# Three expert groups finished during the blocks of the fourth in a hybrid decoder step

## The chip, the cores and the metric

The kernel runs on one core of a Trainium2 chip. The metric is the device time of one execution in microseconds (us), as a median over runs. The profile shows one further execution, with its span from the first to the last instruction. Engines are TensorE (PE in the profile, its weight loads PEld), VectorE (DVE), ScalarE (ACT), GpSimd (POOL) and SyncE (SP). SP, ACT and POOL issue DMA transfers; in the list of queues SP's is q1, ACT's is q10 and POOL's is q0. All three share the core's 16 DMA engines.

## What is computed

One layer for 576 tokens (512 of a prompt, 64 of samples), all of width 1024, in float32: a combined projection, windowed attention beside an RWKV-7 scan, an output projection, a layer norm, and then a mixture of experts. The change concerns the last step alone:

```python
# routed_moe: 16 experts in 4 groups, the best group is chosen, then the top 2 experts inside it
idx = best[..., None] * EXPERTS_PER_GROUP + local
w_sel = w_sel / w_sel.sum(-1, keepdims=True)
h = silu(einsum("btd,edf->btef", x, w_gate)) * einsum("btd,edf->btef", x, w_up)
h = h * gates[..., None]
ffn = einsum("btef,efd->btd", h, w_down)
x = layer_norm(ALPHA * x + ffn, ln2_g, ln2_b)
```

Each token thus uses two experts, both of one group. An expert's three weight matrices are 2 MB each.

## The kernel before

**Blocks.** Once the router is done, every pair (token, expert) has a slot. The slots form 13 blocks of 128 rows (`NBLK` = 13, numbered 0 to 12), and `LANES` says which expert fills which 32-row lanes. Experts are numbered x = 0 to 15 in the order of use. Blocks 0 to 9 hold the first three groups (x = 0 to 11); blocks 10 (x = 12), 11 (x = 13 and 14) and 12 (x = 14 and 15) hold the last group. For block b:

- POOL gathers 128 rows of x from DRAM (`gather`, tensor `x_rows`).
- TensorE turns them (`turn_xg`), multiplies by the gate and up weights (`gate_up`, each half some 7 us), turns the product (`turn_h`) and multiplies by the down weights (`down`, some 7 us). The order on TensorE is `gate_up(b)`, `turn_xg(b+1)`, `down(b-1)`, `turn_h(b)`.
- ScalarE does `silu`, half of `xg_copy`, `h_copy` and half of `y_copy`, and issues the store of the block's 128 result rows to DRAM (tensor `expert_rows`, semaphores `y_st0` and `y_st1` by the parity of b).
- VectorE does `h_mul` (silu times up), the other half of `xg_copy` and the other half of `y_copy`. `down(b)` waits for `y_copy(b-1)`, since both use PSUM banks 5 and 6.

**Weights.** Each of the three matrices has three buffers in SBUF; expert x uses buffer x mod 3, and SP issues its load when the expert three places earlier is done with it (`load_turn`). SP issues in program order; a wait on SP holds up everything behind it.

**The end.** When all 13 blocks are stored, POOL gathers for each of five token tiles (four of 128, one of 64) the two expert rows of each token. VectorE adds them to x, weighted, and normalises; ScalarE gives the root (`root("ln2", i)`); SP stores. The rows of x and the norm's weights have been loaded beforehand into weight buffers that are no longer used. Where an expert has more tokens than its lanes hold, a part behind a branch (`flag_i`) computes the rest; in the profiled execution it is not entered.

Of the kernel before, what the change touches and what calls it, by code (L numbers as in the profile page):

```python
# [8 lines left out]
ALU = mybir.AluOpType  # L9
# [44 lines left out]
PLACES = 3  # L54
BLOCKS = NBLK + OVER
# [85 lines left out]
OUTS = [("y_prompt", (1, NP_, D)), ("y_sample", (NB, TS, D)), ("k_prompt", (1, 1, WIN, 2, HD)),  # L141
# [5 lines left out]
def hymba_step(nc, i_, o_):  # L147

    with ExitStack() as ctx:
# [90 lines left out]
        ln2 = v3(o_rwkv + 2 * 4096 + 5 * D, 2, D)  # L240
# [4 lines left out]
        hh = v3(u, 2, FF); u += 2 * FF  # L245
        hT = [v3(u + n * FF, FT, P) for n in range(2)]; u += 2 * FF
# [32 lines left out]

        OH = small(10 * P // 2).bitcast(BF16).rearrange("p (i c) -> p i c", i=10)  # L280
# [3 lines left out]
        smalli = ctx.enter_context(nc.sbuf_tensor("smalli", [P, 10 + BLOCKS + 1 + OVER + E], I32))  # L284
# [5 lines left out]
        x1d = nc.dram_tensor("x1_rows", [NT, D], F32).ap()  # L290
# [114 lines left out]
        def _(sp):  # L405
# [69 lines left out]
            def load_turn(nm, x, e):  # L475

                n, (W, src) = PLACES, weights[nm]
                if x >= n:
                    sp.wait_ge(sem(nm + "_ps"), LAST[x - n] + 1)
                w = src[0, e:e + 1] if isinstance(e, int) else src[0, bass.ds(e, 1)]  # L480
                sp.dma_start(W[x % n], w.rearrange("a (k p) n -> p (a k) n", p=P)).then_inc(sem(f"w{nm}{x % n}"), 16)
# [24 lines left out]
            sp.wait_ge(sem("slots"), 2)  # L506
            ids = {}
            for x in range(2, E + 2):
                if x < E:
                    ids[x] = SINGLE[x] if x in SINGLE else \  # L510
                        sp.value_load(turn_i[0:1, RANKED[x]:RANKED[x] + 1], min_val=0, max_val=E - 1)
                    load_turn("gate", x, ids[x])
                    load_turn("up", x, ids[x])
                if x >= 4:
                    load_turn("down", x - 2, ids[x - 2])
            sp.wait_ge(sem("gate_ps"), LAST[13] + 1)
            sp.wait_ge(sem("up_ps"), LAST[13] + 1)
# [3 lines left out]
            for i in range(5):  # L521
                r = trows(i)
                sp.dma_start(x1b[0:r, i, :], x1d[i * P:i * P + r, :]).then_inc(sem("ld_norm"), 16)

            sp.wait_ge(sem("slots"), 2)
            more = sp.value_load(flag_i[0:1, :], min_val=0, max_val=OVER)
            with sp.If(more > 0):
                sp.wait_ge(sem("down_ps"), NBLK)
                sp.wait_ge(sem("up_ps"), NBLK)

                def load_more(o):
                    e = sp.value_load(eid_i[0:1, bass.ds(o, 1)], min_val=0, max_val=E - 1)
                    for W, src in ((WG, i_["w_gate"]), (WU, i_["w_up"]), (WD, i_["w_down"])):
                        sp.dma_start(W[0], src[0, bass.ds(e, 1)].rearrange("a (k p) n -> p (a k) n", p=P)) \
# [6 lines left out]
            for i in range(5):  # L541
                sp.wait_ge(sem("y_done"), i + 1)
                r = trows(i)
                dst = o_["y_prompt"][0, i * P:(i + 1) * P, :] if i < 4 else o_["y_sample"].rearrange("b t d -> (b t) d")
                sp.dma_start(dst, x1b[0:r, i, :]).then_inc(sem("out"), 16)
            sp.wait_ge(sem("out"), 16 * 7)
# [3 lines left out]
        def _(pool):  # L550
# [5 lines left out]
            for n in range(OVER * CAP // P):  # L556
                pool.dma_start(ysd[NBLK * CAP + n * P:NBLK * CAP + (n + 1) * P, :], zrow).then_inc(sem("rows_zero"), 16)

# [28 lines left out]
            pool.wait_ge(sem("slots"), 2)  # L587
            more = pool.value_load(flag_i[0:1, :], min_val=0, max_val=OVER)
            with pool.If(more > 0):

                pool.dma_start(tokid[:, :], i_["tokid"][:, :]).then_inc(sem("o_idx"), 16)
                pool.memset(zidx[:, :], 0).then_inc(sem("o_zero"), 1)
                pool.wait_ge(sem("o_zero"), 1)
# [13 lines left out]
                pool.wait_ge(sem("xg_turn"), NBLK)  # L607
# [7 lines left out]
            pool.wait_ge(sem("y_st0"), 16 * ((NBLK + 1) // 2))  # L615
            pool.wait_ge(sem("y_st1"), 16 * (NBLK // 2))
            pool.wait_ge(sem("down_ps"), NBLK)
# [1507 lines left out]
```

## Time and profile before

| | us |
|---|---|
| median of 3 runs | 893.49 (890.58 to 895.07) |
| time of the profiled execution | 889.71 |
| its span | 887.6 |
| TensorE busy | 773.0 (87%) |
| VectorE busy | 346.0 (39%) |
| first to last matmul of the 13 blocks | 546.90 to 839.04 |
| last store of expert rows issued | 839.85 |

Rows of the timeline begin with the start in us from the beginning of the span and the length in us; the engine, the line of the kernel and the operation follow, and in square brackets the idle time before it with what ended it. Rows of the chain of waits give start, length, and the engine or transfer that the chain ran through. DMA rows end with the median time from issue to landing.

### The profile page before, as it was taken

The page shows a single profiled execution, that of the slowest core. Times are in us where ns is not written, and L with a number is a line of the kernel's source. Part 1 is how long each engine was busy: PE and PEld are TensorE (multiplying, and loading weights), DVE is VectorE, ACT ScalarE, POOL GpSimd, SP SyncE. Part 2 cuts the span into 40 slices and gives each one's busy share as a digit, 9 for nine tenths or more (in the row PEclk, how much of TensorE's full clock was granted, in tenths as well). Part 3 has the DMA queues.
Part 4 walks back from the last instruction along what each step waited for, and adds up shares of the span by engine and source line. Part 5 has one row for each costly group of instructions (what it writes and reads, how often), then busy time and mean ns, then how long its engine had stood idle before and what let it go on. Part 6 is the DMA issues. An engine that isn't in the chain of part 4 may idle for free.

```text
span 887.6 us, 15545 instructions
## 1 busy us (share of the span) xinstructions
PE 773.0 (87%) x6833; PEld 475.2 (54%) x6833; DVE 346.0 (39%) x644; ACT 178.4 (20%) x392; POOL 53.2 (6%) x64
## 2 busy tenths in 40 slices
PE   4999999999999789987999944999999999999700
PEld 3777776666688789975645442443344334433200
DVE  1100357878555655547746366000000000000068
ACT  1222135344232222240300010111111111111100
POOL 0020000000000000005130001000000000000040
PEclk8999999999979999999999955999999999999955
DMA  9492111000070000000169503999999999998372
GB/s 315 133 331 71 57 48 47 24 1 1 1 228 4 3 15 5 4 3 1 35 213 396 228 12 88 382 387 337 328 368 395 397 398 395 396 396 335 147 236 83
DMA packets 68808, 160.72 MB, mean 181 GB/s; under 512 B 12660, under 2 KB 15220, under 8 KB 68484
## 3 DMA queue, kind: packets, MB, share of 16 engines
q1 hardware_dynamic: 61296, 132.68, 41.6%
q0 software_dynamic: 4912, 17.83, 5.6%
q10 hardware_dynamic: 2532, 9.21, 2.6%
q8 instruction: 55, 0.90, 0.4%
q14 instruction: 13, 0.11, 0.0%
HBM read 140.50 MB, written 19.24 MB: 180 GB/s over the span
## 4 chain that ended last, share of the span: by engine, by line
PE 79%; DVE 10%; ACT 3%; DMA 3%; issue 2%; POOL 1%; ACTq 0%; POOLq 0%; DVEq 0%
PE ps L1184 21%; PE ps L653 15%; PE ps L1207 10%; PE ps L1064 7%; PE ps L862 2%; PE ps L846 2%; PE ps L880 2%; PE ps L1170 1%; PE ps L834 1%; PE ps L700 1%; DVE arena L1674 1%; PE ps L809 1%; PE ps L672 1%; PE ps L1119 1%; PE ps L889 1%
## 5 line engine op out<-in xcount | busy, mean ns | idle before, releaser
L1184 PE MATMUL ps<-arena 128*32 128x512 f32 (+2 forms) x800 | 183.7, 596 | 1.1 <-ACT arena L1503 1.1
L653 PE MATMUL ps<-arena 128*128 128x256 f32 (+1 forms) x640 | 163.5, 413 | 0.6 <-ACT arena L1266 0.6
L653 PEld LDWEIGHTS ps<-arena 128*128 128x128 f32 x640 | 120.7, 191 | 35.4 <-ACT arena L1266 0.8
L1184 PEld LDWEIGHTS ps<-arena 128*32 128x32 f32 (+2 forms) x800 | 68.1, 139 | 107.7 <-issue 106.0
L1207 PE MATMUL ps<-arena 128*32 128x512 f32 (+2 forms) x400 | 91.7, 593 | 1.4 <-ACT arena L1516 1.4
L2042 DVE TENSOR_TENSOR arena<-arena,ps 128x512 f32<-128x512 f32 x13 | 8.9, 688 | 177.9 <-PE ps L1184 177.9
L1064 PE MATMUL ps<-arena 128*128 128x512 f32 (+1 forms) x160 | 62.9, 594 | 0.0
L1207 PEld LDWEIGHTS ps<-arena 128*32 128x32 f32 (+2 forms) x400 | 33.2, 138 | 51.2 <-issue 49.6
L1064 PEld LDWEIGHTS ps<-arena 128*128 128x128 f32 (+1 forms) x160 | 26.0, 178 | 33.0 <-issue 32.4
L2048 DVE COPY arena<-ps 128x512 f32<-128x512 f32 x13 | 9.0, 692 | 83.2 <-PE ps L1207 83.2
L862 PE MATMUL ps<-arena 64*64 64x64 f32 x672 | 29.1, 221 | 4.0 <-DVE arena L1764 3.8
L581 POOL DMA_INDIRECT arena<-x_rows,smalli x13 | 12.3, 945 | 289.3 <-PE ps L1170 206.2
L1503 ACT ACTIVATE arena<-ps 128x512 f32<-128x512 f32 x13 | 7.8, 597 | 107.5 <-PE ps L1170 107.5
L846 PE MATMUL ps<-arena 64*64 64x64 f32 x672 | 28.6, 221 | 0.0
L1411 ACT ACTIVATE arena<-ps 128x256 f32<-128x256 f32 (+1 forms) x44 | 16.5, 375 | 56.7 <-PE ps L846 56.7
L862 PEld LDWEIGHTS ps<-arena 64*64 64x64 f32 x672 | 25.0, 136 | 5.0 <-DVE arena L1764 4.8
L564 POOL TENSOR_TENSOR arena<-arena 128x512 f32<-128x512 f32 x4 | 4.9, 1230 | 356.5 <-ACT arena L1441 356.5
L846 PEld LDWEIGHTS ps<-arena 64*64 64x64 f32 x672 | 24.9, 137 | 0.2
L1314 ACT ACTIVATE arena<-arena,att_st 128x256 f32<-128x256 f32 (+1 forms) x36 | 17.6, 491 | 35.4 <-DVE att_st L1631 35.4
L1510 ACT ACTIVATE arena<-ps 128x512 f32<-128x512 f32 x13 | 7.8, 597 | 79.8 <-PE ps L1184 79.8
L1596 DVE COPY arena<-ps 128x512 f32<-128x512 f32 x1 | 0.7, 692 | 57.3 <-PE ps L681 57.3
L1516 ACT ACTIVATE arena<-ps 128x512 f32<-128x512 f32 x13 | 7.8, 597 | 75.7 <-PE ps L1193 75.0
(315 smaller groups left out, 990.4 us busy)
## 6 DMA issues: line engine op xcount, KB each, us to landing
arena<-in_w_gate SPq DMA_DIRECT2D x16, 2048.0 KB, 14.8
arena<-in_w_up SPq DMA_DIRECT2D x16, 2048.0 KB, 16.4
arena<-in_w_down SPq DMA_DIRECT2D x16, 2048.0 KB, 20.7
arena<-in_win SPq DMA_DIRECT2D x20, 512.0 KB, 3.7
expert_rows<-arena ACTq DMA_DIRECT2D x13, 512.0 KB, 6.6
expert_rows<-arena POOLq DMA_DIRECT2D x12, 512.0 KB, 8.9
arena<-in_wo SPq DMA_DIRECT2D x1, 4096.0 KB, 12.5
arena<-in_x_prompt ACTq DMA_DIRECT2D x4, 512.0 KB, 8.0
```

The costliest lines, as they stand in the source:

```text
L581: pool.indirect_dma_start(out=xg[0:CAP, e % 2, :], out_offset=None, in_=x1d[:, :], in_offset=bass.IndirectOffsetOnAxis(ap=idx_i[0:CAP, e:e ...
L653: ins = mm(ps[:, bank_of[part, ct], 0:n], ring[:, ct % RING, k, :], xT[:, k, lo:lo + n], start=k == 0, stop=k == KT - 1)
L846: ins = mm(ps[r, bank, c], X[g][r, c], ident[r, r], start=True, stop=True)
L862: ins = mm(ps[r, 4 + g, c], BG[g][r, s * P + 64:(s + 1) * P], X[g][r, c], start=True, stop=True)
L880: ins = mm(ps[r, 6 + g, c], XT[g][r, c], W1[g][r, c], start=True, stop=True)
L1064: ins = mm(half, m, wo[:, k, h * 512:(h + 1) * 512], start=k == 0, stop=k == KT - 1)
L1184: ins = mm(ps[lo:hi, bank, :], xgT[b % 2][:, k, lo:hi], W[x % 3][:, k, :], start=k == 0, stop=k == KT - 1)
L1207: ins = mm(ps[lo:hi, 5 + h, :], hT[b % 2][:, k, lo:hi], WD[x % 3][:, k, h * 512:(h + 1) * 512], start=k == 0, stop=k == FT - 1)
L1314: A(Sn[:, g, :], Sn[:, g, :], ACT.Exp, bias=st[:, 1, g:g + 1], accum_out=st[:, 3, g:g + 1])
L1411: T.up(A(XT[g][:, 0:W], ps[:, bank, 0:W], ACT.Copy), "xt2_ev")
L2042: T.up(TT(hh[0:R_, b % 2, :], sg[0:R_, b % 2, :], ps[0:R_, 3, :], ALU.mult), "h_ready")
L2048: T.up(dve.tensor_copy(yst[0:R_, b % 2, 512:D], ps[0:R_, 6, :]), "y_dve")
```

## The change

The last group's blocks start at `LATE` = 10. The early part of the result is made while they run:

- `y_copy` stores blocks 0 to 9 to `expert_rows` as before, and blocks 10 to 12 to a tensor of their own, `late_rows`.
- Five early tiles, one for each token tile. When block 9's rows are stored, POOL gathers the tokens' expert rows (`gather_early`), VectorE adds and normalises (`early_tile`, `combine`), SP stores (`store_rows`). A token of the last group gets a meaningless row here, which is overwritten later. Only two buffers each are there for x, and for either expert row, so `load_rows(2)` waits until the store of tile 0 has landed, and so on.
- These buffers lie in the first gate and up buffers. So the last expert's gate and up weights go to buffer 1 and not 0 (`place`, `load_count`), that is, behind x = 13 and not behind x = 12.
- Two late tiles. VectorE and TensorE make a list of the last group's tokens (`late_list`, `list_i`), up to 256, filled up with row 576. POOL gathers their x, their weights and indices (`token_info`) and, after the last block, their rows from `late_rows`; VectorE combines; POOL scatters the result by the list to `out_y_rows`, which has one row more than there are tokens.
- More than 256 late tokens, or an expert with too many, sets `flag_i`; the branch then does all five tiles again.

Core of the diff (of the routing on VectorE, the small copies and the branch's body are left out):

```diff
+def place(nm, x):
+    return 1 if x == E - 1 and nm != "down" else x % PLACES
...
+            sp.dma_start(infod[0:NP_, :].rearrange("(i p) c -> p i c", p=P), info_i[:, 0:4, :]).then_inc(sem("x1_st"), 16)
+            sp.dma_start(infod[NP_:NT, :], info_i[0:NS, 4, :]).then_inc(sem("x1_st"), 16)
...
+            def load_rows(i):
+                if i >= 2:
+                    sp.wait_ge(sem("out"), 16 * (i + 1))
+                r = trows(i)
+                sp.dma_start(XB[i % 2][0:r], x1d[i * P:i * P + r, :]).then_inc(sem(f"ld_rows{i % 2}"), 16)
...
+            load_turn("down", 13, ids[13])
+            sp.wait_ge(sem("gate_ps"), LAST[12] + 1)
+            sp.wait_ge(sem("up_ps"), LAST[12] + 1)
...
+            load_rows(0)
+            load_rows(1)
+            load_turn("down", 14, ids[14])
+            load_turn("gate", 15, ids[15])
+            store_rows(0)
+            load_turn("up", 15, ids[15])
+            load_rows(2)
+            load_turn("down", 15, ids[15])
+            store_rows(1)
+            load_rows(3)
+            store_rows(2)
+            load_rows(4)
+            store_rows(3)
+            store_rows(4)
...
+            for n in range(LATE, NBLK):
+                pool.dma_start(ysd[n * P:(n + 1) * P, :], zrow).then_inc(sem("rows_zero"), 16)
...
+            pool.wait_ge(sem("up_ps"), LAST[12] + 1)
+            pool.wait_ge(sem("y_st0"), 16 * (LATE // 2))
+            pool.wait_ge(sem("y_st1"), 16 * (LATE // 2))
+            gather_early(0)
+            gather_early(1)
+            pool.wait_ge(sem("xg_turn"), NBLK - 1)
+            gather_late_x(0)
+            gather_early(2)
+            pool.wait_ge(sem("up_ps"), NBLK - 1)
+            gather_late_x(1)
+            gather_early(3)
+            gather_early(4)
...
+            for t in range(TILES2):
+                for n in range(2):
+                    pool.indirect_dma_start(out=YP[:, t, n, :], out_offset=None, in_=ysb[:, :],
+                                            in_offset=bass.IndirectOffsetOnAxis(ap=late_i[:, t, n:n + 1], axis=0)) \
+                        .then_inc(sem(f"yab{t}"), 16)
...
+                pool.indirect_dma_start(out=o_["y_rows"][:, :], in_=XP[t], in_offset=None,
+                                        out_offset=bass.IndirectOffsetOnAxis(ap=list_i[:, t:t + 1], axis=0)) \
+                    .then_inc(sem("late_out"), 16)
...
+            def late_list():
+                pe.wait_ge(sem("chosen"), 3)
+                for t in range(TILES2):
+                    for i in range(5):
+                        ins = mm(ps[:, 7, 4 * t:4 * t + 3], OH[:, 5 * t + i, :], TL[:, i, 0:3], start=i == 0, stop=i == 4)
+                ins.then_inc(sem("route_ps"), 1)
...
+            def combine(x, a, b, ga, gb, r):
+                n = T.n.get("ln2_var", 0)
+                st = lnst[0:r, n % 2]
+                T.link(STT(x, a, ga, x, ALU.mult, ALU.add), "dve_step")
+                T.link(STT(x, b, gb, x, ALU.mult, ALU.add), "dve_step")
...
+                T.up(STT(x, x, st[:, 15:16], ln2[0:r, 1, :], ALU.mult, ALU.add), "y_done")
```

On VectorE, the end of the blocks before: `h_mul` (L2042), `xg_copy` (L1912) and `y_copy` (L2048) alternate up to the last two copies.

```order
L2042 TENSOR_TENSOR arena<-arena,ps 128x512
L1912 COPY arena<-ps 128x512
L2048 COPY arena<-ps 128x512
L2042 TENSOR_TENSOR arena<-arena,ps 128x512
L1912 COPY arena<-ps 128x512
L2048 COPY arena<-ps 128x512
L2042 TENSOR_TENSOR arena<-arena,ps 128x512
L2048 COPY arena<-ps 128x512 x2
```

The same place in the changed kernel, from tile 3 on (L2205 to L2214 are `combine`; L2193 is `h_mul(12)`, L2199 the copies of blocks 11 and 12).

```order
L2205 SCALAR_TENSOR_TENSOR arena<-arena 128x1024
L2206 SCALAR_TENSOR_TENSOR arena<-arena 128x1024
L2208 BN_STATS lnst<-arena 128x6 x2
L2210 BN_AGGR lnst<-lnst 128x2
L2211 SCALAR_TENSOR_TENSOR arena<-arena,lnst 128x1024
L2213 RECIPROCAL lnst<-lnst 128x1
L2214 SCALAR_TENSOR_TENSOR arena<-arena,lnst 128x1024
L2193 TENSOR_TENSOR arena<-arena,ps 128x512
L2205 SCALAR_TENSOR_TENSOR arena<-arena 64x1024
L2206 SCALAR_TENSOR_TENSOR arena<-arena 64x1024
```

Four tiles stand ahead of `h_mul(12)`, and a fifth between it and the copies; tile 0 stands ahead of `h_mul(11)`, tile 1 ahead of the copy of block 10.

On SP, the last weight loads before, ahead of the loads of the norm's rows and of x (L481 is `load_turn`):

```order
L481 DMA arena<-in_w_up 128x8x512
L481 DMA arena<-in_w_down 128x4x1024 x3
L519 DMA arena<-in_ln_g 128x1024
L519 DMA arena<-in_ln_b 128x1024
L523 DMA arena<-x_rows 128x1024 x4
```

The same place in the changed kernel (L507 is `load_turn`, L549 `load_rows`, L554 `store_rows`), from the norm's second row to the store of tile 2:

```order
L560 DMA arena<-in_ln_b 128x1024
L549 DMA arena<-x_rows 128x1024 x2
L507 DMA arena<-in_w_down 128x4x1024
L507 ISA
L507 DMA arena<-in_w_gate 128x8x512
L554 DMA out_y_rows<-arena 128x1024
L507 DMA arena<-in_w_up 128x8x512
L549 DMA arena<-x_rows 128x1024
L507 DMA arena<-in_w_down 128x4x1024
L554 DMA out_y_rows<-arena 128x1024
L549 DMA arena<-x_rows 128x1024
L554 DMA out_y_rows<-arena 128x1024
```

The last expert's gate, up and down loads now stand behind and between the rows of x and the stores of the early tiles.

## Rows read from the trace of the kernel before

**Rows 1.** Who TensorE waited for, 545 to 842: us in total, times, longest.

```profile
PE ps L1207 <- ACT arena L1516: 1.4, 1, 1.4
PE ps L1184 <- ACT arena L1503: 1.1, 2, 0.9
```

**Rows 2.** Busy time by stretch, columns PE, PEld, DVE, ACT, POOL, clock, DMA share, GB/s.

```profile
784.00:806.00 22.00, 22.00 (x157) 8.18 (x156) 2.07 (x3) 2.28 (x4) 0.00 (x0) 1.00 1.03 398
806.00:829.00 23.00, 23.00 (x135) 7.66 (x137) 1.38 (x2) 1.68 (x3) 0.00 (x0) 1.00 0.80 291
```

**Rows 3.** The chain of waits over the end; L1184 `gate_up`, L1207 `down`, L621 gathers.

```profile
801.77 6.87 PE ps L1207 x16
...
809.07 13.91 PE ps L1184 x64
...
831.93 7.11 PE ps L1207 x32
839.85 2.62 DMA expert_rows<-arena
842.72 0.94 POOL arena L621
```

**Rows 4.** VectorE's and SP's timeline: a copy of block 11, tiles, the last store.

```profile
830.06 0.69 DVE L2048 COPY arena<-ps 128x512 f32<-128x512 f32 x1 [6.28 <-PE ps L1207]
...
849.12 1.28 DVE L2069 SCALAR_TENSOR_TENSOR arena<-arena 128x1024 f32<-128x1024 f32 x1 [9.36 <-DMA arena<-expert_rows,smalli]
...
861.21 1.29 DVE L2069 SCALAR_TENSOR_TENSOR arena<-arena 128x1024 f32<-128x1024 f32 x1 [1.22 <-DMA arena<-expert_rows,smalli]
...
866.76 1.29 DVE L2081 SCALAR_TENSOR_TENSOR arena<-arena,lnst 128x1024 f32<-128x1024 f32 x1
...
884.23 0.50 SPq L545 DMA_DIRECT2D out_y_sample<-arena  x1
```

**Rows 5.** Landing times: gathers issued at 842.72 and 854.05; loads of the first projection.

```profile
arena<-expert_rows,smalli POOLq DMA_INDIRECT x1, 4.4
...
arena<-expert_rows,smalli POOLq DMA_INDIRECT x1, 7.1
...
arena<-in_win SPq DMA_DIRECT2D x20, 512.0 KB, 3.7
```

**Rows 6.** Landing times of block 9's store (issued 788.00) and a gather (757.57).

```profile
expert_rows<-arena ACTq DMA_DIRECT2D x1, 512.0 KB, 6.3
...
arena<-x_rows,smalli POOLq DMA_INDIRECT x1, 8.0
```

**Rows 7.** DMA queues from 762.5 to 763.0: packets, MB, share of 16 engines.

```profile
q0 software_dynamic: 27, 0.11, 54.4%
q1 hardware_dynamic: 28, 0.10, 48.4%
```

**Rows 8.** Timeline: `xg_copy(1)`, the route's matmuls, a cast of their result.

```profile
564.04 0.69 DVE L1912 COPY arena<-ps 128x512 f32<-128x512 f32 x1
...
538.53 0.70 PE L1150 MATMUL ps<-arena 128*128 128x13 bf16 x20 [6.57 <-DVE arena L1994]
...
539.27 0.17 DVE L2002 CAST smalli<-ps 128x13 int32<-128x13 f32 x1
```

**Rows 9.** Expert 15's loads (SP's timeline; landings from 773.26, 778.69), `silu(11)`.

```profile
773.26 1.88 SPq L481 DMA_DIRECT2D arena<-in_w_gate  x1
...
arena<-in_w_gate SPq DMA_DIRECT2D x1, 2048.0 KB, 19.4
...
arena<-in_w_up SPq DMA_DIRECT2D x1, 2048.0 KB, 20.3
...
793.93 0.60 ACT L1510 ACTIVATE arena<-ps 128x512 f32<-128x512 f32 x1 [5.96 <-PE ps L1184]
```

**Rows 10.** `gate_up(0)` and `gate_up(1)` in the chain; clock (0.50) after the last matmul.

```profile
546.90 16.23 PE ps L1184 x32
...
564.84 14.00 PE ps L1184 x32
...
842.00:844.00 2.00, 0.00 (x0) 0.00 (x0) 0.00 (x0) 0.43 (x1) 0.98 (x2) 0.50 0.00 0
```

More of the change, by code:

```diff
@@ L54, with load_count @@
 PLACES = 3
+LATE = FIRST[12]
+EARLY_ROWS = LATE * CAP
+LATE_ROWS = (NBLK - LATE) * CAP
+TILES2 = 2
+def place(nm, x):
+    return 1 if x == E - 1 and nm != "down" else x % PLACES
+def load_count(nm, x):
+    return 6 if x == E - 1 and nm != "down" else x // PLACES + 1
 BLOCKS = NBLK + OVER
@@ L1525, in y_copy @@
                 act.wait_ge(sem("y_dve"), b + 1)
[L1526 removed]
+                dst = ysd[b * CAP:(b + 1) * CAP, :] if b < LATE else ysb[(b - LATE) * CAP:(b - LATE + 1) * CAP, :]
+                act.dma_start(dst, yst[0:R_, b % 2, :]).then_inc(sem(f"y_st{b % 2}"), 16)
             xg_copy(0)
[L1529 removed]
+            for b in range(NBLK - 2):
                 silu(b)
[L1531 to L1533 removed]
+                xg_copy(b + 1)
+                h_copy(b)
+                if b:
                     y_copy(b - 1)
[L1535 to L1537 removed]
+            silu(NBLK - 2)
+            root("ln2", 0)
+            xg_copy(NBLK - 1)
+            root("ln2", 1)
+            h_copy(NBLK - 2)
+            y_copy(NBLK - 3)
+            silu(NBLK - 1)
+            root("ln2", 2)
+            root("ln2", 3)
+            root("ln2", 4)
+            y_copy(NBLK - 2)
+            h_copy(NBLK - 1)
             y_copy(NBLK - 1)
+            root("ln2", 5)
+            root("ln2", 6)
             act.wait_ge(sem("slots"), 2)
@@ L2054, in _ @@
                 if b:
                     y_copy(b - 1)
-            y_copy(NBLK - 1)
+            early_tile(0)
+            h_mul(NBLK - 2)
+            xg_copy(NBLK - 1)
+            early_tile(1)
+            y_copy(NBLK - 3)
+            early_tile(2)
+            early_tile(3)
+            h_mul(NBLK - 1)
+            early_tile(4)
+            y_copy(NBLK - 2)
+            y_copy(NBLK - 1)
+            dve.wait_ge(sem("late_in"), 16 * 2 * TILES2)
+            for t in range(TILES2):
+                dve.wait_ge(sem(f"yab{t}"), (128, 96)[t])
+                gates = late_i[:, t, 2:4].bitcast(F32)
+                combine(XP[t], YP[:, t, 0, :], YP[:, t, 1, :], gates[:, 0:1], gates[:, 1:2], P)
```

229 lines of the change are left out of this document (148 added, 81 removed).

## Prediction

> **What bounds the kernel now.** I read four views in this order. First TensorE's waits over the thirteen expert blocks: 2.5 us in all, and only on ScalarE, none on a weight load [rows 1]. Then busy time by block: TensorE is busy for the whole of each block, with the DMA engines full beside it (398 GB/s) until the last block, where they have room (291 GB/s) [rows 2]. So the blocks are bound by TensorE's matmuls, with little free transfer capacity. Third, the chain of waits over the end: `down(12)` starts at 831.93, the last store of expert rows is issued at 839.85, the first gather at 842.72, and from there the chain is gathers and VectorE up to 884.2 [rows 3, 4]. Last, VectorE's timeline in that tail: it starts at 849.12, and one tile of 128 tokens takes from 861.21 to 868.04, 6.83 us, seven instructions in series [rows 4]. From the last store to the end of the span are 887.6 - 839.85 = 47.8 us in which TensorE does nothing. This is what the change goes after. All times are on the clock of this execution (span 887.6, its time 889.71). The median of the runs shown, 893.49, lies 3.8 higher; I make the sum against the span and add it to that median.
>
> **The tail that goes.** Behind the last store now stand two tiles, not five. The store, the two gathers of the first tile and their landing stay as they are: 839.85 to 849.12, 9.3 us [rows 3, 4]. Two tiles: 2 x 6.83 = 13.7. The scatter follows the second tile on POOL (0.25 for its wake-up, as 842.47 to 842.72 [rows 3]). The trace has no scatter. Bounds are an indirect gather on idle engines, 4.4 from issue to landing, and the last of ten queued gathers, 7.1 [rows 5]; I take 4.4, because nothing else moves by then, and 0.5 for the end. The first tile's scatter is over by then (6.83 > 4.4). Together 28.2 instead of 47.8: **-19.6**.
>
> **What the five early tiles cost: the chain on VectorE.** Here the order of instructions decides, not the share of busy time. In the changed program VectorE runs in line: tile 0, `h_mul(11)`, `xg_copy(12)`, tile 1, `y_copy(10)`, tiles 2 and 3, `h_mul(12)`, tile 4, `y_copy(11)`. TensorE's `down(12)` waits for `y_copy(11)`, since it writes the same PSUM banks, so all five tiles lie ahead of the last seven matmul microseconds of the kernel. Before, those copies waited for nobody but TensorE. So the question is when the tiles can start and how fast they follow.
>
> - Tile 0. Its gathers wait for block 9's rows in DRAM: stored at 788.00, landed 6.3 later, 794.3. A gather beside full weight queues takes 8.0 [rows 6]; its partner, queued behind, adds its own 0.52 MB at half the engines' rate (0.11 MB in half a microsecond while both queues are active [rows 7]), 2.4. Start 794.5 + 8.0 + 2.4 = 804.9, end 811.7. `h_mul(11)` and `xg_copy(12)` (0.69 each [rows 8]) come behind it, so block 12 can start at 813.1 instead of 809.07 [rows 3]. Tile 1 to 819.9, `y_copy(10)` to 820.6.
> - Weights. Expert 15's gate load was issued at 773.26 and landed 19.4 later, 16 us ahead of its use at 809.07 [rows 3, 9]. Now it shares the buffer of expert 13 and is issued at 793.9, when block 11's gate half is done [rows 9], and up 15 stands on SP's queue behind the store of tile 0. A ledger of SP's queue: up 15 landed at 778.69 + 20.3 = 799.0 [rows 9], some 0.8 after its last byte; in its place now stand the norm rows and two tiles of x. Behind them: down 14 (2.10 MB), gate 15 (2.10) and, on POOL's queue, five gathers (2.62): 6.82 MB at 0.398 MB/us [rows 2], 17.1 us from 798.2: gate 15 is in at 815.3. Block 12 starts there, not at 813.1; this is covered by the next step.
> - Tile 2's rows of x may be loaded only when the store of tile 0 has landed, and stand on SP's queue behind up 15. From 815.3: store 0 (0.52), up 15 (2.10), tile 2's gathers (1.05), a late gather (0.52), block 10's rows (0.52), the rows themselves (0.52): 5.23 MB, 13.1 us, and 0.8 to land: 829.2. VectorE, free at 820.6, waits 8.6. Tile 2 to 836.0.
> - Tile 3. Store 1 stands behind down 15: 2.10 + 0.52 + tile 3's gathers 1.05 = 3.67 MB, 9.2 us from 828.4, landed 838.4. The load on a now idle queue takes 3.7, as a 512 KB column of the first projection [rows 5]: 842.1. Another wait of 6.1. Tile 3 to 848.9, `h_mul(12)` to 849.6. Tile 4's rows (store 2 landed about 843, plus 3.7) are there. Tile 4 to 856.4.
> - `y_copy(11)` then takes the way it takes now: copy at 830.06, `down(12)` at 831.93 [rows 3, 4], 1.87. `down(12)` starts at 858.3: **+26.4**. TensorE is done with `down(11)` near 841.4 (gate half from 816.1, up half from about 827.5 when up 15 is in, two halves and `down` at 6.9 to 7.1), so it idles twice, for some 8 us each.
>
> **Clock.** After 839.04 TensorE stops; three us later its granted clock is 0.50, the lower level (1.2 GHz). The first gate and up half of block 0, started at that level, took 16.23, the next 14.00 [rows 10]. `down(12)` follows an idle time of 8 us: **+2.2** (0 if the clock should hold, as it does over the 2 us before 831.93: 7.11 there against 6.87 [rows 3]).
>
> **The list of late tokens.** Ten small matmuls ahead of `turn_h(0)` (twenty took 0.70), then four small VectorE steps (about 0.2 each; a cast from PSUM is 0.17) ahead of `xg_copy(1)`, whose end `gate_up(1)` waits for (564.04 + 0.69, start 564.84) [rows 8, 10]. 0.35 + 0.8 + a hop: **+1.3**, at least 0.4, once.
>
> **Edits at nothing.** Some thirteen more small VectorE steps and two stores ahead of the first weight loads: about 3 us later, hidden, since TensorE waits for no weight in any block [rows 1]; without that cover they would cost these 3. Five more zero stores at the start and the table loads for the roots stand where ScalarE and POOL wait for TensorE or VectorE anyway. The roots block ScalarE's `h_copy(11)` and `y_copy(11)`, but end before VectorE's side of the same step.
>
> **Sum.** -19.6 + 26.4 + 2.2 + 1.3 = **+10.3 us**: span 897.9, time 900.0, median 893.49 + 10.3 = **903.8**. Low end of the terms: one of the two waits for rows gone (-6), clock held (-2.2); high end: scatter at 7.1 (+2.7), gathers two us later (+2). That is 896 to 909 for this case.
>
> **Rivals.**
> *No wait for rows (not slower).* If store and load of a tile take about what transfers on idle queues take, tile 2's rows are there before VectorE is free at 820.6, and the tiles run back to back: 804.9 + 5 x 6.83 + 4 x 0.69 = 841.8, `down(12)` at 843.7, +11.8; with -19.6 and +1.3 that is -6.5, with the clock -4.3: 887 to 889. It decides at one point: whether store 0 and rows 2 (issued at 811.7) land by 820.6. For it: in the last block the engines are at 291 GB/s [rows 2]. Against it: up 15, 2.10 MB, stands between store and load on the same queue, and loads landed 19 to 20 us after issue here [rows 9]. The Trainium skill ("DMA: Bandwidth & Descriptors", Anatomy of one DMA) fits one transfer as about 2.0 us plus its bytes at 436 GB/s, an estimate of 3.2 us for 512 KB; by that the store and load would take 6.4 and this rival would hold. The loaded rows speak against that price: 6.3 and 8.0 for the same size [rows 6].
> *The tiles are hidden, as the change says.* The earliest possible chain: gathers at idle speed (842.72 to 849.12, 6.4 [rows 3, 4]) from 794.3, no waits: 800.7 + 34.2 + 2.8 + 1.9 = 839.6, still +7.7: -19.6 + 7.7 + 0.4 = -11.5, 882. Even so the last block waits; fully hidden it cannot be.
> *Scatter onto one row.* If the groups are near even (576/4 = 144 tokens), most of the second late tile are fillers, all written to row 576. If 120 rows of 4 KB to one address go at a sixteenth of 398 GB/s, that is 19 us instead of 1.3: 903.8 + 18 = 922. The trace of before has no write of that kind, so the price is a bound, not a row.
> *Fallback.* With over 256 late tokens the kernel would redo everything; not expected with four groups.
>
> **How the numbers follow.** Forecast 0.62 (896 to 909, nearly all above 898); one wait for rows gone and clock held 0.13 (895 to 898); no wait 0.14 (887 to 889.5, half on each side of 889.0); hidden 0.05 (882); one row 0.06. A measurement of this kernel tells about 0.5%, 4.5 us, from no change: faster means under 889.0, slower over 898.0. Faster 0.07 + 0.05 = 0.12; same 0.13 + 0.07 = 0.20; slower 0.68. The range 889 to 911 leaves out 0.12 below and some 0.07 above.
>
> **What would show it.** In the changed profile: VectorE's first early tile at 805 and `y_copy(11)` near 856; waits of VectorE for x rows of 6 to 9 us ahead of tiles 2 and 3; TensorE waiting on VectorE before its last `turn_h` and last `down`, 8 us each; a tail of 28 us behind the last store. Wrong if tile 2 starts before 822, if tile 0 starts well before 803, or if the two late tiles end more than 30 us after the last store.

## The result, and the profile after

The changed kernel takes **905.22 us** (median, 902.76 to 906.48); the kernel before, run beside it, 893.19. The ratio is **1.0145, interval 1.0117 to 1.0172**: slower, by 12 to 13 us. The forecast was 903.8, slower at 0.68. The profiled execution took 904.04 (span 902.2, against 887.6 before, +14.6).

TensorE's waits over the blocks, before 2.5 us in all [rows 1]. Columns: line, what it waited for, us in total, times, longest. L1290 is `gate_up`, L1299 `turn_h`, L1313 `down`, L2193 `h_mul`, L1632 ScalarE's `h_copy`.

```profile
PE ps L1299 <- DVE arena L2193: 10.9, 2, 5.9
PE ps L1313 <- ACT arena L1632: 7.5, 1, 7.5
PE ps L1290 <- issue: 6.3, 2, 5.3
```

VectorE's waits from 780 to 905, L2205 being the first step of a tile:

```profile
DVE arena L2205 <- DMA arena<-expert_rows,smalli: 19.7, 1, 19.7
...
DVE arena L2205 <- DMA arena<-x_rows: 13.6, 2, 10.2
DVE arena L2205 <- DMA arena<-late_rows,smalli: 10.3, 1, 10.3
```

TensorE waits for VectorE, and VectorE for transfers. The 5.3 us under `issue` stand ahead of block 12's up half and end when up 15 lands (issued at 816.84, landed 15.8 later; the half starts at 832.73). The 7.5 us under ScalarE's name are VectorE's too: `h_copy(12)` stands on ScalarE behind `y_copy(11)`, whose store waits for VectorE's half.

VectorE's timeline shows where: starts of the tiles (L2205), of `h_mul` (L2193) and of `y_copy` (L2199).

```profile
809.32 1.29 DVE L2205 SCALAR_TENSOR_TENSOR arena<-arena 128x1024 f32<-128x1024 f32 x1 [19.70 <-DMA arena<-expert_rows,smalli]
...
816.24 0.68 DVE L2193 TENSOR_TENSOR arena<-arena,ps 128x512 f32<-128x512 f32 x1
...
817.44 1.28 DVE L2205 SCALAR_TENSOR_TENSOR arena<-arena 128x1024 f32<-128x1024 f32 x1
...
824.36 0.68 DVE L2199 COPY arena<-ps 128x512 f32<-128x512 f32 x1
...
835.26 1.29 DVE L2205 SCALAR_TENSOR_TENSOR arena<-arena 128x1024 f32<-128x1024 f32 x1 [10.21 <-DMA arena<-x_rows]
...
845.71 1.29 DVE L2205 SCALAR_TENSOR_TENSOR arena<-arena 128x1024 f32<-128x1024 f32 x1 [3.43 <-DMA arena<-x_rows]
...
852.63 0.68 DVE L2193 TENSOR_TENSOR arena<-arena,ps 128x512 f32<-128x512 f32 x1
...
853.23 1.27 DVE L2205 SCALAR_TENSOR_TENSOR arena<-arena 64x1024 f32<-64x1024 f32 x1
...
860.10 0.68 DVE L2199 COPY arena<-ps 128x512 f32<-128x512 f32 x1
```

The last `h_mul` and the last `y_copy` ahead of `down(12)` stand in a row with the tiles and pass only when the tiles have passed. The chain of waits, over the same end (start, length, what it ran through; a DMA row names the tensors written and read):

```profile
799.23 9.96 DMA arena<-expert_rows,smalli
...
809.32 1.30 DVE arena L2205
...
824.47 17.48 DMA out_y_rows<-arena
...
841.96 3.72 DMA arena<-x_rows
...
845.71 1.30 DVE arena L2205
...
861.95 9.37 PE ps L1313 x32
...
872.11 2.62 DMA late_rows<-arena
...
876.80 5.45 DMA arena<-late_rows,smalli
...
882.35 1.30 DVE arena L2205
...
890.21 3.56 DMA out_y_rows<-arena,smalli
```

The chain comes to TensorE only for `down(12)`; ahead of it stand VectorE's tiles, a store of 17.5 us and the load that waits for it. The store is tile 1's, and three transfers on SP's queue are ahead of it: the rest of up 15 (in until 832.6), rows 2 (until 835.2) and down 15's 2 MB. The span's +14.6 adds up like this: `down(12)` starts at 861.95 instead of 831.93 [rows 3], +30.0; from its start to the last store of rows it takes 10.16 instead of 7.92, +2.2; and from that store (872.11, before 839.85 [rows 3]) to the end 30.1 instead of 47.8, -17.7. Of the +30.0, 2.5 are there already when block 11 starts (789.25 against 786.77): 2.1 when block 0 starts (549.00 against 546.90), 2.0 of it ahead of the router in code that is in both kernels, then 0.9 for the list of late tokens, less 0.5 by which block 0's first half ran faster.

### The profile page after: what moved, and what is told of

It reads as the page before. It is cut to its first block, busy times and chain, and to the rows that moved or that the text cites. A ratio compares the mean times of both kernels' runs of the same rounds, so it can differ in the third digit from the quotient of the medians.

```text
span 902.2 us, 15639 instructions
## 1 busy us (share of the span) xinstructions
PE 783.9 (87%) x6843; PEld 480.6 (53%) x6843; DVE 365.1 (40%) x684; ACT 181.1 (20%) x396; POOL 65.9 (7%) x79
## 4 chain that ended last, share of the span: by engine, by line
PE 73%; DVE 12%; DMA 7%; ACT 3%; issue 3%; POOL 0%; ACTq 0%; POOLq 0%; DVEq 0%
PE ps L1290 17%; PE ps L759 15%; PE ps L1313 9%; PE ps L1170 7%; PE ps L968 2%; PE ps L952 2%; DMA out_y_rows<-arena 2%; PE ps L986 2%; PE ps L940 1%; PE ps L1276 1%; PE ps L806 1%; DVE arena L1802 1%; DMA arena<-expert_rows,smalli 1%; PE ps L915 1%; PE ps L778 1%
## 5 line engine op out<-in xcount | busy, mean ns | idle before, releaser
L1290 PE MATMUL ps<-arena 128*32 128x512 f32 (+2 forms) x800 | 186.7, 604 | 7.6 <-issue 6.3
L1290 PEld LDWEIGHTS ps<-arena 128*32 128x32 f32 (+2 forms) x800 | 69.3, 141 | 116.3 <-issue 115.0
L1313 PE MATMUL ps<-arena 128*32 128x512 f32 (+2 forms) x400 | 94.0, 606 | 7.5 <-ACT arena L1632 7.5
L2193 DVE TENSOR_TENSOR arena<-arena,ps 128x512 f32<-128x512 f32 x13 | 8.9, 686 | 145.8 <-PE ps L1290 145.8
L1313 PEld LDWEIGHTS ps<-arena 128*32 128x32 f32 (+2 forms) x400 | 33.7, 141 | 59.2 <-issue 51.3
L2199 DVE COPY arena<-ps 128x512 f32<-128x512 f32 x13 | 9.0, 690 | 73.0 <-PE ps L1313 73.0
L1596 ACT ACTIVATE lnst<-lnst,ln_eps 128x1 f32<-128x1 f32 (+1 forms) x12 | 3.5, 294 | 125.5 <-DVE lnst L2210 71.3
L1619 ACT ACTIVATE arena<-ps 128x512 f32<-128x512 f32 x13 | 7.7, 595 | 100.4 <-PE ps L1276 100.4
L1626 ACT ACTIVATE arena<-ps 128x512 f32<-128x512 f32 x13 | 7.8, 597 | 74.7 <-PE ps L1290 74.7
```

The lines of the kernel that those rows point to most:

```text
L1290: ins = mm(ps[lo:hi, bank, :], xgT[b % 2][:, k, lo:hi], W[place(nm, x)][:, k, :], start=k == 0, stop=k == KT - 1)
L1313: ins = mm(ps[lo:hi, 5 + h, :], hT[b % 2][:, k, lo:hi], WD[x % 3][:, k, h * 512:(h + 1) * 512], start=k == 0, stop=k == FT - 1)
```

## The experiments

"The changed kernel" below is the one just shown. Times are medians, ratios are to the kernel before on the same chip. The theory is the prediction's: VectorE's order, the tiles' work in it and the waits for x rows together hold TensorE's last block. The rival is that expert 15's weights, which now come late, are the loss.

**1. The order alone.**

```diff
 VectorE:                     ScalarE:
             early_tile(2)                root("ln2", 2)
-            early_tile(3)   -            root("ln2", 3)
             h_mul(12)       -            root("ln2", 4)
-            early_tile(4)                y_copy(11)
             y_copy(11)                   h_copy(12)
+            early_tile(3)   +            root("ln2", 3)
             y_copy(12)                   y_copy(12)
+            early_tile(4)   +            root("ln2", 4)
```

> The changed kernel with VectorE's and ScalarE's order alone altered: h_mul(12) and y_copy(11) stand ahead of early tiles 3 and 4 (tile 3 between y_copy(11) and y_copy(12), tile 4 behind y_copy(12)). The late tiles' gathers count on another semaphore; no other instruction differs. Theory (VectorE's order holds TensorE's last block): tile 2 still starts at about 835 and ends at about 842, so h_mul(12) comes at 842.5 instead of 852.6, y_copy(11) at about 849 instead of 860.1 and down(12) at about 849.5 instead of 862.0; the time falls by 10 to 15, to 890 to 895 (of the changed kernel's 905.2), and the tail behind the last store stays at about 30. Rival (expert 15's weights, held up by the buffer place and by store 0 on SP's queue, are the loss): the weights land where they did, down(12) moves by under 4 and the time stays above 901.

Measured: **889.14**, ratio 0.9986 (0.9955 to 1.0017). TensorE's timeline at the end, L1290 being the two halves of block 12 and L1313 `down(11)` and `down(12)`:

```profile
817.88 9.22 PE L1290 MATMUL ps<-arena 128*64 128x512 f32 x32 [0.40 <-DMA arena<-in_w_gate]
831.24 8.80 PE L1290 MATMUL ps<-arena 128*64 128x512 f32 x32 [4.13 <-issue]
839.97 7.07 PE L1313 MATMUL ps<-arena 128*32 128x512 f32 x64
...
848.97 7.09 PE L1313 MATMUL ps<-arena 128*64 128x512 f32 x32 [1.34 <-ACT arena L1632]
```

`down(12)` comes at 848.97, the forecast to half a microsecond, with the weights as late as before (block 12 at 817.9, the changed kernel 818.5). It also takes 7.09 instead of 9.34, since TensorE waits 1.3 ahead of it and not 7.5; together 15.2 us, where the profiled spans differ by 14.7 and the medians by 16.1. Moving two tiles in a row of instructions takes back the whole loss against the kernel before. The theory holds, and the rival falls as the cause of the loss. The late weights are not free, though: TensorE still waits 4.1 us here until up 15 is in (and 5.6 for VectorE ahead of `turn_h(11)`), and the shorter tail pays for it.

**2. The weights alone, from the other side.**

```diff
-            store_rows(0)
             load_turn("up", 15, ids[15])
+            store_rows(0)
             load_rows(2)
```

> The changed kernel with one swap in SP's order: expert 15's up weights are asked for ahead of the store of early tile 0 instead of behind it, so that they need not wait for tile 0. Theory (VectorE's order is the bound): the load is issued at about 797 instead of 816.8, up(12) starts at about 828 instead of 832.7, h_mul(12) still waits for tile 3, and the time stays within 3 of the changed kernel's (902 to 908). Rival (the late weights are the loss): down(12) moves forward with up(12), 5 or more, time 900 or less.

Measured: **906.2**, ratio 1.0148 (1.0112 to 1.0184): as the changed kernel. SP's timeline (issues of the weight load, the store of tile 0, the load of rows 2):

```profile
808.73 2.29 SPq L507 DMA_DIRECT2D arena<-in_w_up  x1
821.54 0.36 SPq L554 DMA_DIRECT2D out_y_rows<-arena  x1
833.99 0.34 SPq L549 DMA_DIRECT2D arena<-x_rows  x1
```

This execution is 5.4 later from before block 11 on (794.69 against 789.25). Block 12 no longer waits for up 15 in its middle, yet `down(12)` starts at 868.16 - 5.4 = 862.7, 0.8 later than in the changed kernel. The store now takes 12.5 us, since it stands behind up 15, which lands at 832.7 (in the changed kernel the store landed in 3.2: issued at 816.36, the load that waits for it at 819.57), and the load behind it 5.2 (in the changed kernel 15.6, behind up 15). Store and load together cost much the same (17.7 against 18.9): up 15's 2 MB stand between one end and the other, whichever of the two is behind them. (The load came at 808.7, not at 797 as expected: it first waits for block 11's up half.)

**3. The buffer place in the kernel before.** Expert 15's gate and up weights go to buffer 1, down 13 and 14 are issued ahead of them; nothing else of the change.

```diff
-                n, (W, src) = PLACES, weights[nm]
+                n, (W, src) = place(nm, x), weights[nm]
...
+            load_turn("down", 13, ids[13])
+            load_turn("down", 14, ids[14])
+            load_turn("gate", 15, ids[15])
+            load_turn("up", 15, ids[15])
```

> The kernel before with the change's other half alone: expert 15's gate and up weights go to buffer 1, behind expert 13's block instead of expert 12's, and down 13 and 14 are asked for ahead of them; all tokens are still finished behind the last store. Theory (the buffer place costs TensorE little): gate(12) starts within 2 of where it did and the time is 893 within 3. Rival (the place is a large part of the loss): gate(12) or up(12) waits 4 to 8 and the time is 897 to 901.

Measured: **890.62**, ratio 0.9998 (0.9974 to 1.0022). Block 12 starts at 809.36 without a wait (before 809.00; this execution is 0.4 later from block 11 on). Landing of gate 15 here:

```profile
arena<-in_w_gate SPq DMA_DIRECT2D x1, 2048.0 KB, 9.4
```

and in the changed kernel:

```profile
arena<-in_w_gate SPq DMA_DIRECT2D x1, 2048.0 KB, 21.7
```

The late place costs nothing as long as the early tiles' rows do not share the transfer engines. The place alone is not the loss; what is moved beside it makes the load late.

**4. The tiles' work left out.** VectorE's five sums and norms are replaced by two tiny instructions.

```diff
-                combine(XB[i % 2][0:r], YA[i % 2][0:r], YB[i % 2][0:r], ...)
+                T.link(dve.memset(st[:, 12:14], 1.0), "ln2_var")
+                dve.wait_ge(sem("ln2_sd"), n + 1)
+                T.up(dve.reciprocal(st[:, 15:16], st[:, 14:15]), "y_done")
```

> The changed kernel with the arithmetic of the five early tiles left out on VectorE (one small write to release ScalarE's root and one reciprocal stand in for it), so the early tokens' outputs are x rows, not the reference's; every load, gather, store and wait stays. It prices VectorE's own 5 x 7 us apart from the waits for x rows. Theory (order, work and waits together): tiles 2 and 3 still wait for their x rows, whose loads stand behind stores and weights on SP's queue, so that h_mul(12) comes at 838 to 844 instead of 852.6 and the time falls by 8 to 15, to 890 to 897. Rival (VectorE's occupancy alone is the bound): all five tiles' 35 us go off the chain, down(12) starts at about 834 to 837 and the time falls by 25 or more, to 880 or less.

Measured: **894.17**, ratio 1.0037 (1.0007 to 1.0067). 33 us of VectorE's work (busy 365.1 with it, 331.7 without) bring 11 by the medians. VectorE's waits, L2224 being the first step of a tile here:

```profile
DVE lnst L2224 <- DMA arena<-x_rows: 31.0, 3, 19.2
```

And TensorE's:

```profile
PE ps L1290 <- DMA arena<-in_w_gate: 13.3, 1, 13.3
```

The waits for x rows grow from 13.6 to 31.0 and fill the place of the work; and with tile 2's gathers going out sooner, gate 15 now lands 28.0 after its issue. The rival "occupancy alone" falls: taking VectorE's work away does not take the transfers away.

**5. A third buffer for x rows** (with up 15 ahead of store 0).

```diff
+        XB.append(v2(o_ring + 8192 - D, D))
...
             load_rows(0)
             load_rows(1)
+            load_rows(2)
```

> The changed kernel, with its order on VectorE, and a third buffer for x rows: rows 0, 1 and 2 are all asked for at once, expert 15's up weights ahead of store 0, and rows 3 and 4 wait for stores 0 and 1. No arithmetic differs. It takes away most of the wait for x rows alone. Theory (order, work and waits together): tile 2 starts with its gathered rows at about 828 instead of 835.3, tile 3 right behind it at about 835 to 838, h_mul(12) comes 6 to 10 earlier, tile 4 waits for its rows, and the time falls by 4 to 9, to 896 to 901, still above the kernel before. Rival (the waits for x rows are hidden under other waits): down(12) and the time move by less than 2.

Measured: **899.16**, ratio 1.0091 (1.006 to 1.0123), 6 below the changed kernel. Tile 2 starts at 826.0, tile 3 at 834.7, `h_mul(12)` at 841.58 (11 earlier, more than expected), but then tile 4 waits 5.4 for its rows, ahead of `y_copy(11)`, and `down(12)` comes at 856.34, 5.6 earlier. The waits for x rows fall from 13.6 to 6.8, and this half of them is worth these 6; the order is worth 15 to 16. What the other half is worth, this run does not show.

**6 and 7. Another order throughout.** Weights first on SP's queue, copies ahead of tiles on VectorE:

```diff
 SP:      down 13
+         down 14, gate 15, up 15
          norm rows, x rows 0 and 1
-         down 14, gate 15, store 0, up 15, rows 2, down 15, ...
+         down 15, store 0, rows 2, store 1, ...
 VectorE:
-         tile 0, h_mul(11), xg_copy(12), tile 1, y_copy(10), tiles 2 and 3, h_mul(12), tile 4, y_copy(11), y_copy(12)
+         h_mul(11), xg_copy(12), y_copy(10), tile 0, h_mul(12), tile 1, y_copy(11), tile 2, y_copy(12), tiles 3 and 4
 GpSimd (first kernel only):
+            pool.wait_ge(sem("up_ps"), NBLK - 1)
             gather_early(0)
```

> The changed kernel in another order throughout: down 14, gate 15 and up 15 are asked for before the norm's rows and the x rows, down 15 before store 0; GpSimd's first early gathers wait until block 11's up matmuls are done; on VectorE h_mul(11), xg_copy(12) and y_copy(10) stand ahead of early tile 0, h_mul(12) between tiles 0 and 1, y_copy(11) behind tile 1, y_copy(12) behind tile 2, tiles 3 and 4 behind that; ScalarE's order is matched to it. Theory (the chain is VectorE's order and what it waits for; with these out of TensorE's way the shorter tail is left as a gain): block 12 starts at 810 to 813, down(12) at 833 to 838, tiles 3 and 4 and the late gathers run side by side, the tail behind the last y store is about 30 to 33, and the time is 873 to 884, 1 to 2% under the kernel before. Rival (what the early tiles need, 4 MB in some 15 us beside the last weights, comes late whatever the order): tile 0 or gate(12) starts after 820, and the time is 887 or more.

> The kernel with the weights first, without the gathers' extra wait for block 11's up matmuls: the first early gathers go out some 6 to 7 earlier, while gate 15 is on its way. Theory: gate 15 then lands 3 to 8 later than with the wait, block 12 starts that much later, tile 0 starts earlier, and the time lies 0 to 6 above the one with the wait. Rival (the transfers do not slow each other): block 12 starts at the same time and the time is the same or lower by up to 3.

Measured: **886.52**, ratio 0.9942 (0.992 to 0.9965), and without the gathers' wait **885.64**, ratio 0.9929 (0.9901 to 0.9956). Both are faster than either kernel, by less than the theory had it: the first is 2.5 above its upper end. TensorE runs block 12 without a wait (811.63), but VectorE's waits in this kernel (L2206 is here the first step of a tile) show the rival at work:

```profile
DVE arena L2206 <- DMA arena<-x_rows: 14.0, 3, 12.0
```

And its chain of waits:

```profile
804.96 18.95 DMA arena<-x_rows
824.00 1.30 DVE arena L2206
```

The x rows, now behind the weights, take 19 us, tile 0 starts at 824.0, tile 1 ends at 838.5 and holds `y_copy(11)`, so `down(12)` comes at 839.28 instead of 833 to 838. In the second kernel block 12 starts at 813.72, after 1.4 of waiting for gate 15: the gathers do slow that load (16.1 to land instead of 9.9, 6.2 more, within the 3 to 8 expected). But only 1.4 us of it reach TensorE, and they do not show in the total, which was expected 0 to 6 higher.

**8 and 9. The rows first again**, tiles 0 and 1 ahead of `h_mul(12)`; then the third x buffer besides.

```diff
 SP:
-         down 14, gate 15, up 15, norm rows, rows 0 and 1, down 15, store 0, ...
+         norm rows, rows 0 and 1 (9: and 2), down 14, gate 15, up 15, down 15, store 0, ...
 VectorE:
-         ... tile 0, h_mul(12), tile 1, y_copy(11), ...
+         ... tile 0, tile 1, h_mul(12), y_copy(11), ...
```

> The kernel with the weights first (with the gathers' wait for block 11's up matmuls), with the norm's rows and x rows 0 and 1 asked for ahead of down 14 and gate 15 again, as the change has them (at about 781 instead of 804), down 15 still ahead of store 0; VectorE: tiles 0 and 1 both ahead of h_mul(12), behind y_copy(10). In the kernel with the weights first, tile 0 waited 12 us for its x rows, which stood 19 us in SP's queue behind the weights. Theory (the chain is the order, and only so many bytes land per us, at about 400 GB/s, from 785 to 825): tile 0 starts at 813 to 818 instead of 822.7, block 12 at 812 to 817 instead of 811.6 since 2 MB more stand ahead of gate 15, down(12) at 833 to 840, and VectorE's last late tile ends 4 to 10 earlier: time 877 to 884. Rival (the early tiles do not set the end once they are off TensorE's path): time within 2 of the kernel with the weights first (886.5).

> The kernel with the rows first, plus the third buffer for x rows (rows 0 to 2 asked for at once, rows 3 and 4 behind stores 0 and 1). Theory: tile 2 then waits for its gathered rows alone, its wait for x rows falls from some 3 to 8 to under 3, tiles 3 and 4 follow without a wait, and the time lies 1 to 5 below that with two buffers. Rival (the late tiles wait for the late gathers, whatever the early tiles do): no difference over 1.5.

Measured: **887.13**, ratio 0.9933 (0.9908 to 0.9959), and **891.53**, ratio 0.9988 (0.9969 to 1.0008). Both expectations missed. Block 12's matmuls on TensorE's timeline in 8, with the wait ahead of them in brackets:

```profile
818.13 16.84 PE L1291 MATMUL ps<-arena 128*64 128x512 f32 x64 [4.56 <-DMA arena<-in_w_gate]
```

VectorE's wait for ScalarE in 8:

```profile
DVE lnst L2214 <- ACT lnst L1597: 9.5, 1, 9.5
```

The same two in 9, block 12 first:

```profile
826.32 16.18 PE L1293 MATMUL ps<-arena 128*64 128x512 f32 x64 [9.33 <-DMA arena<-in_w_gate]
```

and the wait for ScalarE:

```profile
DVE lnst L2216 <- ACT lnst L1599: 13.6, 1, 13.6
```

Tile 0 starts early (815.4, and 818.9 in an execution that is 3.4 later; in 6 it was 824.0, not the 822.7 that the expectations of 8 and 10 give), but gate 15, with those rows ahead of it, lands 19.3 and 24.1 us after its issue, where it took 9.9 in 6. (The step from 19.3 to 24.1 is more than the 0.5 MB of rows 2 explain, 1.3 us at 400 GB/s; the rest stays open.) And ScalarE's root of tile 0 stood behind `silu(12)`, which waits for that gate half: a second chain through a third engine, which the rewritten order brought in. So 8 says little on the tiles' place, and 9 loses more than it gains by asking for rows 2 early.

**10 and 11. The rows between gate 15 and up 15**, the root ahead of the SiLU; then the same with the second gather of each early tile left out.

```diff
 SP:
-         ... gate 15, up 15, norm rows, rows 0 and 1, down 15, ...
+         ... gate 15, norm rows, rows 0 and 1, up 15, down 15, ...
 GpSimd (11 only):
-                for n, dst in ((0, YA), (1, YB)):
+                for n, dst in ((0, YA),):
```

> The kernel with the weights first, with the norm's rows and x rows 0 and 1 asked for between gate 15 and up 15 (at about 797 to 799 instead of 804 to 806), ScalarE's root of tile 0 ahead of the SiLU of block 12, and tiles 0 and 1 both ahead of h_mul(12) on VectorE. Up 15 is first needed at about 818, so that there is room ahead of it. Theory (the bytes asked for ahead of a load are what it waits for): gate 15 still lands by 812, the x rows land at 812 to 817 instead of 823.9, tile 0 starts at 814 to 818 instead of 822.7, down(12) at 834 to 838, VectorE's last late tile ends 2 to 7 earlier than there, time 878 to 884. Rival (what is gained for the rows is lost for the weights): up(12) waits 3 or more for up 15, down(12) at 840 or later, time 885 or more.

> The kernel with the rows between gate 15 and up 15, with the second gather of every early tile left out (VectorE adds the first gathered rows twice, so early tokens' outputs are not the reference's); every instruction on VectorE stays. It takes 1.05 MB away from the stretch in which up 15 is on its way (tiles 0 and 1, 0.52 MB each). Theory (the weights wait for bytes: some 0.4 MB per us land, whoever asks): up 15 lands 2 to 3 us sooner after its issue (21.4 there), up(12) waits 3 to 4.5 instead of 6.2, down(12) comes 2 to 3 sooner, time 1 to 4 lower (885 to 888). Rival (up 15 is late for another reason, its place in its queue): its landing and up(12)'s wait change by less than 1.

Measured: 10 takes **888.58**, ratio 0.9972 (0.9952 to 0.9993). Tile 0 starts at 813.7 and gate 15 is in time, as the theory had it, but up 15 is not: the rival. 11 takes 883.2, ratio 0.9912 (0.9885 to 0.9939). TensorE's wait ahead of `up(12)` in 10:

```profile
PE ps L1291 <- issue: 6.2, 1, 6.2
```

and in 11:

```profile
PE ps L1291 <- issue: 3.7, 1, 3.7
```

The landing of up 15 in 10:

```profile
arena<-in_w_up SPq DMA_DIRECT2D x1, 2048.0 KB, 21.4
```

and in 11:

```profile
arena<-in_w_up SPq DMA_DIRECT2D x1, 2048.0 KB, 18.9
```

1.05 MB fewer in that stretch, at the 404 GB/s that the engines move there, are 2.6 us; landing and wait fall by 2.5 each. So up 15 waits for bytes here, and bytes that another queue asks for count too. (The time falls by 5.4, by the medians and by the ratios alike, more than the 1 to 4 expected; the profiled spans differ by 3.0. Fewer bytes also free the tiles behind, but I have not taken that apart.)

I take this as the reason why 6, 7, 8 and 10 all end between 885 and 889, whatever comes first. The transfer engines' rows from 785 to 825 (columns as in [rows 2]; last two: share and GB/s) and in the ten us behind, in the buffer-place kernel (3):

```profile
785.00:825.00 40.00, 40.00 (x245) 14.21 (x247) 3.45 (x5) 3.96 (x7) 0.00 (x0) 1.00 0.98 365
825.00:835.00 10.00, 8.65 (x70) 2.83 (x64) 0.69 (x1) 1.19 (x2) 0.00 (x0) 1.00 0.32 109
```

and in the weights-first kernel (6):

```profile
785.00:825.00 40.00, 40.00 (x232) 14.77 (x232) 3.76 (x5) 5.24 (x8) 4.69 (x5) 1.00 1.02 395
825.00:835.00 10.00, 8.21 (x72) 2.36 (x68) 9.72 (x13) 0.29 (x1) 3.04 (x3) 1.00 0.71 245
```

The engines were nearly full before the change (365 GB/s); 30 GB/s more over 40 us are 1.2 MB, not the 4 MB that two early tiles with the norm's rows want. The room lies behind 825, and a tile that starts there ends too late to be hidden.

These four also end alike on VectorE. Its timeline in 6 (L2206 is the first step of a tile; tile 2, then the first late tile):

```profile
840.66 1.28 DVE L2206 SCALAR_TENSOR_TENSOR arena<-arena 128x1024 f32<-128x1024 f32 x1 [1.53 <-DMA arena<-x_rows]
...
863.30 1.27 DVE L2206 SCALAR_TENSOR_TENSOR arena<-arena,smalli 128x1024 f32<-128x1024 f32 x1
```

The late tile no longer waits for its gathered rows, as it did for 10.3 us in the changed kernel: it follows tile 4 directly, in 7, 8 and 10 too. In all four tile 2 starts between 840.7 and 842.7, the first late tile between 863.3 and 865.5, and the span ends 19.8 to 19.9 later. So from tile 2 on VectorE's five tiles, which follow each other with waits of at most 1.5 us, set the end, and not the late gathers. What holds tile 2 until then differs: late x rows in 6 and 7, late weights of expert 15 in 8 and 10.

## Why the prediction was right, and where its terms were off

**The frame.** It forecast +10.3; the medians moved by +12.0, the profiled spans by +14.6. The spans' figure holds 1.6 us from code that did not change; the rest is -17.7 for the tail, +27.5 for the chain, +2.2 for the clock and +0.9 for the list.

**The chain on VectorE (+26.4 forecast).** Measured 27.5, counted from block 11's start. The steps, less the 2.5 by which block 11 starts later:

| | forecast | measured - 2.5 |
|---|---|---|
| tile 0 starts | 804.9 | 806.8 |
| gate 15 lands | 815.3 | 815.8 |
| up half of block 12 starts | 827.5 | 830.2 |
| tile 2 starts (wait for rows) | 829.2 (8.6) | 832.8 (10.2) |
| tile 3 starts (wait for rows) | 842.1 (6.1) | 843.2 (3.4) |
| tile 4 starts | 849.6 | 850.7 |
| `down(12)` starts | 858.3 | 859.5 |

The mechanism is the one forecast, and runs 1, 2 and 4 bear it out from three sides. The step that decided was the ledger of bytes: what stands ahead on a queue, divided by what the engines move, gave gate 15's landing to 0.5 us and tile 3's start to 1.1. The two waits of TensorE that were forecast at some 8 us each came as 5.0 ahead of `turn_h(12)` and 7.5 ahead of `down(12)`; two more, 5.9 ahead of `turn_h(11)` and 5.3 for up 15, stood in front of block 12's halves.

Part of this agreement is luck. Tile 2 started 3.6 later than forecast, and this did not reach tile 3, which waits for store 1. The transfer engines' rows from gate 15's landing to that of rows 2, then to that of store 1 (columns as in [rows 2]):

```profile
818.30:835.20 16.90, 11.35 (x38) 3.80 (x40) 6.53 (x9) 4.43 (x6) 4.12 (x4) 0.80 1.00 372
818.30:842.00 23.70, 18.15 (x72) 6.06 (x76) 13.07 (x17) 4.72 (x7) 4.12 (x4) 0.85 0.95 361
```

Up to rows 2 the engines moved 6.3 MB where the ledger had 5.23, up to store 1 8.6 where it had 8.90. So its sum held and its order of landing did not; that part of down 15, issued 0.45 us behind rows 2, moved beside them is likely but not shown. Tile 0's 1.9 us are three smaller misses: block 9's store landed 0.4 later, the first gather went out 0.6 later behind it, and the pair of gathers took 11.2 us (797.98 to 809.2) instead of 10.4.

**"No wait for rows" (the rival that was not slower, 0.14).** Its point was whether store 0 and rows 2 land by 820.6. The store did land at once (3.2 us), though the loaded rows that the prediction held against this took 6.3 and 8.0. But the load behind it took 15.6, since up 15's 2 MB stood ahead of it, issued 2.7 us sooner on the same queue. The rival failed at its second half. The Trainium skill ("DMA: Bandwidth & Descriptors", Anatomy of one DMA) gives an estimate of 3.2 us for 512 KB; its fit is for one transfer by itself, issued by GpSimd, while store and load went out on SP's queue. The trace agrees with it for the store (3.2 us) and not for the load with a queue ahead of it (15.6).

**The tail (-19.6 forecast, -17.7 measured).** The two tiles took 13.9 us (882.35 to 896.28) instead of 13.7, the way from the last store to the first late tile 10.24 instead of 9.3 (GpSimd issues the first gather 3.45 behind the store, before 2.87 [rows 3], and the second gather takes 5.45 to land). The scatter with the end of the program is the rest: it was issued at 896.56 and landed 3.3 later, and 2.3 follow to the end of the span, where 0.5 was put. Only the scatter itself was cheaper than its lower bound of 4.4.

**"Scatter onto one row" (0.06) is out.** With 136 late tokens (by the reference's router on the kernel's inputs) the second late tile writes 8 tokens and 120 fillers to row 576; its scatter took 3.3, the first tile's, all to different rows, 3.6. (The prediction's price mixes two counts: its 144 tokens leave 112 fillers, 18.4 us at its rate, and the 120 that it names are 19.8.)

**The clock (+2.2).** `down(12)` took 9.34 instead of 7.11. It started at the lower level, 7.5 us after TensorE's last work, and ended at the higher; the granted clock is the third number from the right:

```profile
862.00:864.00 2.00, 2.00 (x6) 0.72 (x8) 0.00 (x0) 0.00 (x0) 0.00 (x0) 0.50 0.99 279
...
868.00:870.00 2.00, 2.00 (x12) 0.70 (x10) 0.00 (x0) 0.00 (x0) 0.00 (x0) 1.00 0.04 8
```

That the size came out to 0.1 us is luck: in runs 2, 4, 5, 6 and 7 `down(12)` took 8.55 to 8.88 behind waits of 3.6 to 12.5 us, and not longer behind longer ones (8.78 behind 3.6 in 4, 8.55 behind 12.5 in 5); behind 1.3 in run 1 it took 7.09. Block 12's gate and up halves ran slow too (8.88 and 8.60), which the sum had at nothing. This stayed hidden here, since `turn_h(12)` behind them waited 5.0 us for `h_mul(12)`.

**The list (+1.3).** Measured 0.9.

**"The tiles are hidden" (0.05)** is not what happened, and its floor was not reached by any order tried here. The prediction gave that case 882 from gathers at idle speed; the best complete kernel takes 885.64. It took no account that the hidden work's bytes displace the last expert's weights, which runs 8 to 11 show, nor that VectorE's own row of tiles then sets the end.

## What to carry to other kernels

Work moved under a busy engine is hidden only if the engine that does it has nothing behind it in its own instruction order that the busy engine needs; put the small copies that TensorE waits for ahead of the moved tiles, and the same change goes from 1.4% slower to no difference, without removing an instruction. Then count the moved bytes: where the transfer engines are already full beside the matmuls, each byte for the moved work delays a weight load by its share, and the gain of the shorter tail is paid back there. A reordered program can bring a third engine into the chain (a root behind a SiLU), so the orders of all engines have to be read together.

## What the runs showed of the hardware

- A 512 KB store on SP's queue took 3.2 us when little stood ahead of it, 12.5 with up 15's 2 MB ahead of it (experiment 2), and 17.5 behind the rest of up 15, x rows and down 15; the same 512 KB of x rows took 3.7 with nothing ahead and 19.0 behind weights and norm rows (6). The size of a transfer said little about its time here.
- TensorE's granted clock in a stretch of unchanged code differs between executions, and what stands behind comes sooner or later with it. From 200 to 300 us in experiment 1, whose block 11 starts at 788.93; the clock is the third number from the right:

```profile
200.00:300.00 100.00, 93.33 (x1396) 74.86 (x1394) 62.14 (x117) 33.19 (x78) 0.00 (x0) 0.95 0.18 52
```

  and in experiment 2, whose block 11 starts at 794.69:

```profile
200.00:300.00 100.00, 94.30 (x1322) 75.52 (x1322) 59.39 (x114) 32.54 (x76) 0.00 (x0) 0.91 0.18 52
```

  So one profiled execution can stand 5 us off another without any cause in the edit, and times late in the span are better compared from the start of the last undisturbed block.
- 120 of a scatter's 128 rows went to one and the same address, and this cost nothing that can be seen (landed in 3.3 us, against 3.6 for 128 different rows).
